# One block for the projection and the sampled stage, fox queries projected last, chunk loads spread over the fox pairs

### What does this kernel compute?

```python
def project(h, w_in, b_gate, b_forget):
    z = jnp.einsum('btd,dc->btc', h, w_in)
    q_n, k_c, v_c, k_s, v_s, k_w, v_w, g, q_f, k_f, v_f, f = jnp.split(z, splits, axis=-1)
    ...

def compress(k, pe, w1, w2):
    ...
    c = k[:, : n_chunks * CMP_STRIDE].reshape(B, n_chunks, CMP_STRIDE, G, Dh)
    blk = jnp.concatenate([c[:, i:i + n_cmp] for i in range(r)], axis=2)
    blk = blk + pe[None, None, :, None, :]
    flat = jnp.transpose(blk, (0, 1, 3, 2, 4)).reshape(B, n_cmp, G, CMP_BLOCK * Dh)
    return jax.nn.gelu(flat @ w1) @ w2

def mixer_sample(h, past_nsa, past_fox, past_logf, win_buf, ...):
    q_n, k_c, v_c, k_s, v_s, k_w, v_w, gates, q_f, k_f, v_f, logf = project(h, w_in, b_gate, b_forget)
    kc, vc, c_end, ovl, ksb, vsb = nsa_full_keys(cat(past_nsa[:, :, 0], k_c), cat(past_nsa[:, :, 1], v_c), ...)
    ...
    o_n, o_f = attend_block(t_pos, q_n, gates, q_f, ck[:, P:], kw, vw, w_pos, kc, vc, c_end, ovl, ksb, vsb, ...)
```

### What does the change do?

`build_a` writes into the same block as `build_b` and `build_c`. What the barrier ordered is now ordered by semaphores, made ahead of both: the new `projected` waits until all projected tiles are stored, and ScalarE and VectorE call it before their first copy into `chunksT`, GpSimd before it clears a part of it; TensorE waits for the scaled tiles whose banks it takes. In `PLAN` the fox queries come last. ScalarE issues `w1` at the start of the fox keys and values and one sequence of `chunks` after each of their four pairs. GpSimd loads the sampled fox queries after the projection and the new fox keys before its end.

```diff
--- before.py
+++ after.py
@@ -80,8 +80,8 @@
 
 
     loops = [dict(name="q_n", col=0, pairs=2, turn=False), dict(name="nsa_kv", col=512, pairs=2, turn=True),
-             dict(name="win_kv", col=1024, pairs=1, turn=True), dict(name="q_f", col=1304, pairs=2, turn=False),
-             dict(name="fox_kv", col=1816, pairs=4, turn=True)]
+             dict(name="win_kv", col=1024, pairs=1, turn=True), dict(name="fox_kv", col=1816, pairs=4, turn=True),
+             dict(name="q_f", col=1304, pairs=2, turn=False)]
     n = t = 0
     stored = [16, 16]
     for l in loops:
@@ -169,9 +169,11 @@
         chunk_loaded = [sem(f"chunk_loaded{n}") for n in range(2)]
 
         env = dict(locals())
-        build_a(nc, a, o, c, env)
         middle = root.enter_context(ExitStack())
         env["block"] = middle.enter_context(nc.Block())
+        env["z_copied"], env["turn_copied"], env["key_stored"] = sem("z_copied"), sem("turn_copied"), sem("key_stored")
+        env["zt_stored"], env["nat_stored"] = [sem(f"zt_stored{s}") for s in range(2)], [sem(f"nat_stored{s}") for s in range(2)]
+        build_a(nc, a, o, c, env)
         build_b(nc, a, o, c, env)
         with ExitStack() as ffn:
             with ExitStack() as later:
@@ -200,6 +202,13 @@
 
 TURN_BANKS = (0, 1, 2, 6, 7)
 EARLY = KD * N + 2 * 2 * PAGES * 2 * P
+
+
+def projected(eng, env):
+
+    for s in range(2):
+        eng.wait_ge(env["zt_stored"][s], 16 + 16 * (NZ // 2))
+        eng.wait_ge(env["nat_stored"][s], NAT_STORED[s])
 
 
 def early_tiles(nc, ctx):
@@ -288,7 +297,7 @@
         w_lo = sb("w_lo", [P, 2, KD, P], F32R)
         gf_bias = sb("gf_bias", [GF, 1])
         key_high, key_low = env["key_high"], env["key_low"]
-        key_high_set, key_low_set, key_stored = sem("key_high_set"), sem("key_low_set"), sem("key_stored")
+        key_high_set, key_low_set, key_stored = sem("key_high_set"), sem("key_low_set"), env["key_stored"]
         key_parts = env["key_parts"]
         x_loaded = [sem(f"x_loaded{t}") for t in range(QT + 1)]
         mix_gain_loaded, const_loaded, ident_loaded = sem("mix_gain_loaded"), sem("const_loaded"), sem("ident_loaded")
@@ -305,16 +314,13 @@
         w_high = sem("w_high")
         w_split = sem("w_split")
         z_done = sem("z_done")
-        z_copied = sem("z_copied")
-        zt_stored = [sem(f"zt_stored{s}") for s in range(2)]
+        z_copied, turn_copied, zt_stored, nat_stored = (env[k] for k in ("z_copied", "turn_copied", "zt_stored", "nat_stored"))
         turned = sem("turned")
-        turn_copied = sem("turn_copied")
-        nat_stored = [sem(f"nat_stored{s}") for s in range(2)]
         gf_stored = sem("gf_stored")
         win_moved = sem("win_moved")
 
         W = a["w_in"][0].rearrange("(k p) n -> p k n", p=P)
-        block = ctx.enter_context(nc.Block())
+        block = env["block"]
 
         @block.sync
         def _(sp):
@@ -373,9 +379,7 @@
                     sp.wait_ge(pages_loaded, 16)
                 if l is not PLAN[-1]:
                     load_lf(*LF_SEAM[l["name"]])
-            for s in range(2):
-                sp.wait_ge(zt_stored[s], 16 + 16 * (NZ // 2))
-                sp.wait_ge(nat_stored[s], NAT_STORED[s])
+            projected(sp, env)
             sp.wait_ge(gf_stored, 64)
 
         @block.gpsimd
@@ -442,8 +446,7 @@
                         g, p, e = h // R, h // 2, h % 2
                         pool.dma_start(q_nsa[g * DH:(g + 1) * DH, :, h * TS:(h + 1) * TS],
                                        zT[TILE["q_n"] + p, e * DH:(e + 1) * DH, T:N].rearrange("d (s t) -> d s t", t=TS)).then_inc(new_loaded, 16)
-                        pool.dma_start(q_fox[e * DH:(e + 1) * DH, :, p * 40 + e * TS:p * 40 + (e + 1) * TS],
-                                       zT[TILE["q_f"] + p, e * DH:(e + 1) * DH, T:N].rearrange("d (s t) -> d s t", t=TS)).then_inc(new_loaded, 16)
+                    pool.dma_start(k_new[:, 2:6, :], zT[TILE["fox_kv"]:TILE["fox_kv"] + 4, :, T:N].rearrange("n p t -> p n t")).then_inc(new_loaded, 16)
                     pool.dma_start(k_new[:, 0, :], zT[TILE["nsa_kv"] + 2, :, T:N]).then_inc(new_loaded, 16)
                     pool.dma_start(k_new[:, 1, :], zT[TILE["win_kv"], :, T:N]).then_inc(new_loaded, 16)
 
@@ -612,14 +615,12 @@
             nc.scalar.activation(lf_abs[:, :], lf_abs[:, :], ACT.Ln, bias=1.0).then_inc(head_act, 1)
             act.sem_inc(turn_copied, 2)
             for l in PLAN:
-                if l["name"] == "q_f":
-                    act.wait_ge(gf_stored, 64)
+                if l["name"] == "fox_kv":
                     for kv in range(2):
                         for half in range(2):
                             act.dma_start(w1[half * DH:(half + 1) * DH, kv], a["cmp_w1"][0, kv].rearrange("(t d) n -> d t n", d=DH)).then_inc(w1_loaded, 16)
+                    act.wait_ge(gf_stored, 64)
                     act.wait_ge(pages_loaded, 16)
-                    for b in range(4):
-                        load_sequence(act, a, pages, chunks, b, chunk_loaded[b // 2])
                 if not l["turn"]:
                     continue
 
@@ -656,6 +657,8 @@
                             key_parts_of(i * 2 + l["n0"] + 1, s)
                 for i in range(l["pairs"]):
                     pair(i, [s for s in range(2) if l["n0"] + 2 * i + s in KEY_TILES])
+                    if l["name"] == "fox_kv":
+                        load_sequence(act, a, pages, chunks, i, chunk_loaded[i // 2])
             act.wait_ge(key_stored, 64 * len(KEY_TILES))
 
         @block.vector
@@ -767,7 +770,7 @@
                         pair(i, ahead=n + 2 < NZ, keys=[s for s in range(2) if n + s in KEY_TILES])
 
 
-LF_SEAM = {"q_n": (0, 0), "nsa_kv": (0, 1), "win_kv": (1, 0), "q_f": (1, 1)}
+LF_SEAM = {"q_n": (0, 0), "nsa_kv": (0, 1), "win_kv": (1, 0), "fox_kv": (1, 1)}
 
 
 def loop(eng, count, body):
@@ -941,6 +944,7 @@
     ident, psum, sem, pages, w1, chunks = (env[k] for k in ("ident", "psum", "sem", "pages", "w1", "chunks"))
     pages_loaded, w1_loaded, chunk_loaded = (env[k] for k in ("pages_loaded", "w1_loaded", "chunk_loaded"))
     zT, oT_dram, kc_dram, vc_dram = (env[k] for k in ("zT", "oT_dram", "kc_dram", "vc_dram"))
+    z_copied, turn_copied = env["z_copied"], env["turn_copied"]
     lf_loaded, w2_loaded, cleared, setup_loaded, new_loaded = (env[k] for k in ("lf_loaded", "w2_loaded", "cleared", "setup_loaded", "new_loaded"))
     nsa_out_stored, fox_out_stored, filled, k_cmp, v_cmp = (env[k] for k in ("nsa_out_stored", "fox_out_stored", "filled", "k_cmp", "v_cmp"))
     lf_rows, q_nsa, q_fox, k_new, lf_new, gates, iota = (env["ahead"][k] for k in ("lf_rows", "q_nsa", "q_fox", "k_new", "lf_new", "gates", "iota"))
@@ -1095,11 +1099,18 @@
                     for q in range(SEQ4):
                         pool.dma_start(nsa_page[:, p, q, :], a["cache_nsa_kv"][0, bass.ds(ids[p, q], 1)].rearrange("o p a g d -> (o p) (a g d)")[:, 2 * P:4 * P]).then_inc(nsa_loaded[p // 4], 16)
 
-            pool.memset(chunksT[:, :, :, 4, :], 0.0).then_inc(cleared, 1)
-            pool.dma_start(k_new[:, 2:6, :], zT[TILE["fox_kv"]:TILE["fox_kv"] + 4, :, T:N].rearrange("n p t -> p n t")).then_inc(new_loaded, 16)
             pool.wait_ge(pages_loaded, 16)
             read_four(0)
+            pool.wait_ge(z_copied, NZ + 2)
+            projected(pool, env)
+            pool.wait_ge(env["key_stored"], 64 * len(KEY_TILES))
+            pool.memset(chunksT[:, :, :, 4, :], 0.0).then_inc(cleared, 1)
             load_nsa(0)
+            with nc.allow_non_contiguous_dma(reason="four tokens of a head"):
+                for h in range(H):
+                    p, e = h // 2, h % 2
+                    pool.dma_start(q_fox[e * DH:(e + 1) * DH, :, p * 40 + e * TS:p * 40 + (e + 1) * TS],
+                                   zT[TILE["q_f"] + p, e * DH:(e + 1) * DH, T:N].rearrange("d (s t) -> d s t", t=TS)).then_inc(new_loaded, 16)
             for r in range(RN):
                 four = slice(r * SEQ4, (r + 1) * SEQ4)
                 pool.dma_start(v_new[:, r, 0:P], nsa_kv_sample[0, four, :, 3].rearrange("s t g d -> (s t) (g d)")).then_inc(v_new_loaded, 16)
@@ -1134,6 +1145,10 @@
                 before = B.before[job]
                 if before is not None:
                     ENG[B.engine[before]].wait(pe, ("ev", before))
+                else:
+                    pe.wait_ge(z_copied, NZ + 1 if B.bank[job] < 3 else NZ + 2)
+                    if B.bank[job] >= 6:
+                        pe.wait_ge(turn_copied, 2 + 3 * NTURN)
                 return psum[:, B.bank[job], :]
 
             def wait_ev(job):
@@ -1444,6 +1460,7 @@
                 DVE.wait(act, (f"max_{kind}", r))
                 ACTS.done(nc.scalar.activation(s[:, :], s[:, :], ACT.Exp, bias=stat[:, at:at + 1], scale=1.0, accum_out=stat[:, at + 4:at + 5]), (f"exp_{kind}", r))
 
+            projected(act, env)
             for st in range(2):
                 for job, engine, _ in compress_jobs():
```

(1 more changed line is left out.)

### What did one profiled run look like?

The page is one execution under the profiler, slowest core; times in us unless marked ns, Lnnn a source line. Parts: engine busy times, 40 slices in busy tenths (PEclk is TensorE's granted clock), DMA queues, the critical chain, the costliest instruction groups (busy, mean ns, idle before and its releaser), DMA issues. The chain is left out here.

```text
span 1814.3 us, 35398 instructions
## 1 busy us (share of the span) xinstructions
PE 1720.4 (95%) x13557; PEld 1576.0 (87%) x13557; DVE 1008.4 (56%) x1892; ACT 724.4 (40%) x1439; POOL 300.9 (17%) x629
## 2 busy tenths in 40 slices
PE   8999999798897999999988999999999999999998
PEld 6999999676574888887867889999999999999998
DVE  4533342124354766666656567766666664666665
ACT  5101010222233777777766541233333332344343
POOL 3000015420503444353530000000000000000000
PEclk9999999899998999999998999999999999999999
DMA  5547976645999212120102232222222225131112
GB/s 142 189 131 190 227 223 118 198 141 176 307 327 283 71 40 68 28 79 24 72 1 82 94 122 71 72 83 94 71 71 71 96 81 218 62 123 48 45 46 102
DMA packets 146082, 212.63 MB, mean 117 GB/s; under 512 B 23994, under 2 KB 102249, under 8 KB 145859
## 3 DMA queue, kind: packets, MB, share of 16 engines
q1 hardware_dynamic: 114114, 143.36, 24.9%
q0 software_dynamic: 16480, 52.41, 9.6%
q10 hardware_dynamic: 15328, 14.72, 3.4%
HBM read 163.11 MB, written 51.49 MB: 118 GB/s over the span
## 5 line engine op out<-in xcount | busy, mean ns | idle before, releaser
L196 PE MATMUL psum<-h_parts,down_hi 128*128 128x352 f32 x528 | 171.6, 325 | 5.9 <-DVE h_parts L3316 4.3
L196 PE MATMUL psum<-x_hi,w_hi 128*128 128x352 f32 x528 | 170.6, 323 | 1.3 <-issue 1.3
L197 PE MATMUL psum<-h_parts,down_hi 128*128 128x352 f32 x528 | 170.5, 323 | 0.0
L198 PE MATMUL psum<-h_parts,down_lo 128*128 128x352 f32 x528 | 170.5, 323 | 0.0
L197 PE MATMUL psum<-x_lo,w_hi 128*128 128x352 f32 x528 | 170.4, 323 | 0.0
L198 PE MATMUL psum<-x_hi,w_lo 128*128 128x352 f32 x528 | 170.4, 323 | 0.0
L196 PE MATMUL psum<-hf_hi,op_hi 128*128 128x264 f32 x576 | 163.5, 284 | 0.6 <-DVE silu L3297 0.6
L198 PE MATMUL psum<-hf_hi,op_lo 128*128 128x264 f32 x576 | 163.5, 284 | 0.0
L197 PE MATMUL psum<-hf_lo,op_hi 128*128 128x264 f32 x576 | 163.3, 284 | 0.0
L2159 ACT ACTIVATE probs<-psum,neg_max 128x640 f32<-128x640 f32 (+7 forms) x192 | 139.8, 728 | 20.1 <-DVE neg_max L2302 10.6
L2083 PE MATMUL psum<-ident,probs 128*128 128x128 f32 x848 | 129.1, 277 | 5.8 <-ACT probs L2159 4.3
(11 more groups left out here) (456 smaller groups left out, 4254.7 us busy)
## 6 DMA issues: line engine op xcount, KB each, us to landing
fox_ring<-in_cache_fox_kv SPq DMA_DIRECT2D x128, 256.0 KB, 5.4
zT<-z_stage SPq DMA_DIRECT2D x22, 528.0 KB, 4.5
w_ring<-in_w_in POOLq DMA_DIRECT2D x22, 512.0 KB, 5.6
down_ring<-in_w_ffn_down SPq DMA_DIRECT2D x44, 256.0 KB, 2.7
raw<-in_w_ffn_gate SPq DMA_DIRECT2D x9, 1024.0 KB, 7.8
raw<-in_w_ffn_up SPq DMA_DIRECT2D x9, 1024.0 KB, 5.5
h_dram<-stage POOLq DMA_DIRECT2D x8, 1056.0 KB, 6.0
nsa_page<-in_cache_nsa_kv POOLq DMA_DIRECT2D x64, 128.0 KB, 6.3
```

Source lines behind the costliest of these rows:

```text
L196: nc.tensor.matmul(dst, w_hi, x_hi, start=start, stop=False, skip_group_check=onto)
L197: nc.tensor.matmul(dst, w_hi, x_lo, start=False, stop=False, skip_group_check=onto)
L198: return nc.tensor.matmul(dst, w_lo, x_hi, start=False, stop=stop, skip_group_check=onto)
```

### What were the times without the change?

| | before |
|---|---|
| time, median of 3 | 1817.66 us (1813.97 to 1817.69) |
| span of the profiled execution | 1814.3 us |
| PE busy | 1720.4 us (95%) |
| DVE busy | 1008.4 us (56%) |
| ACT busy | 724.4 us (40%) |
| POOL busy | 300.9 us (17%) |
| PE waits from 60 to 326 us, for the copies of turned tiles | 9.3 us |
| PE wait at the first compression transpose | 5.2 us |

### What was predicted before the run?

TensorE, busy 95% of the span, was taken as the limit, losing time at the seam. The seam's 4.3 us gain less 0.8 us for ScalarE gave 1817.66 - 3.5 = 1814.2 us, range 1809.5 to 1818.5 us.

### Did it help?

Run time went up by 0.79%.

The changed kernel takes 1831.31 us (median of 4 runs, 1828.02 to 1832.29) where the kernel before took 1815.82 us beside it. The ratio is 1.0079 with a 95% interval of 1.0061 to 1.0098: slower by 14 us, by that ratio. The profiled execution has a span of 1829.0 us, 14.7 us over the one of before.

A forecast was written before the change was run, and what follows sets the result against it.

The forecast's parts named there:

- The sign: Whole kernel against the one before: faster 0.46, within 0.2% (3.6 us) 0.43, slower 0.11.
- 0.8 us for ScalarE: First fox pair: about 0.8 us lost because ScalarE must do key parts and turns at once after issuing the compression weights.
- The rival that I named: Fox pairs: weight and chunk issues make ScalarE late by some 2.5 us at each of four turns, 1823 us; slower 0.11.
- The moved turn: Last fox pair: its turn moves between two products, making a tile 15.40 us instead of 11.54 us, 3.9 us.
- The seam: Last projection product to first product on compressed chunks: 6.5 + 8.2 us, with the moved turn 18.6 us against 22.9 us.
- the page loads start earlier and nothing needs them sooner: Later stages: they simply move forward, with no time added or taken off for it.
- 6.5 us: Seam: copies into the transposed chunks start about 6.5 us after the last product, following scaling, store, issue and waits.
- the median landing of 4.5 us: Seam: the last projected tile's store lands in the median 4.5 us, and the copies wait for it.
- from the last copy to the first product: End of the seam: about 0.8 us, after eight copies on each engine taking 7.4 us.

### Why was the prediction wrong?

**The sign and the time.** I forecast 1814.2 us, a small gain, in a range of 1809.5 to 1818.5 us; the kernel takes 1831.31 us, 0.8% slower than before. The main cause is the earlier issue of w1: ScalarE spends 19.4 us on four DMA issues, and now the first fox pair's key parts and turn wait behind them. With these four loads issued by GpSimd at the same moment, and nothing else altered, the changed kernel took 1821.80 us instead of 1831.31 us, so 9.5 us of the loss are theirs. The second cause is GpSimd's order at the seam, 4.3 us.

**The step that failed most: 0.8 us for ScalarE.** I saw that it would have to do the first fox pair's work (two sets of key parts, and the copies of the turned tiles) right behind these issues and priced that at 0.8 us; the trace shows 9.2 us. The issues end at 185.2 us and TensorE starts the turn at 188.9 us, which looks like time enough. What I left out is that the next DMA issues go into the same queue: the two key part issues behind w1 took 9.9 us, not 1.1 us, and the copies that TensorE waits for stand behind them in ScalarE's order. The wait was 8.4 us long; the granted clock fell to 0.50 in it, and the work behind it began at that clock, to which I put down the other 0.8 us. The trace of before could have told it. I wrote that ScalarE "then had free time" behind w1; in truth it went on issuing 32 chunk loads until 228.7 us, and the first of these took 9.3 us where most take 0.35 us. Nobody waited for it there. The rival that I named, ScalarE late at each of four turns, was a loss too (1823 us), but not of this form: only the first turn was late, and at the other three the eight chunk issues fitted in.

**The moved turn, right.** The turn of the last fox pair (its tiles transposed on TensorE and copied by ScalarE) now stands between two products. I gave it 3.9 us there, and tiles with a turn take 15.4 us in the changed kernel too, the first excepted.

**The seam, wrong by 6.3 us.** I had the first product on the chunks 14.7 us behind the last projection product; it came 21.0 us behind. I had counted TensorE, VectorE, ScalarE and one store, and no engine that must do something small in between. GpSimd clears a part of the chunk tile, and its order puts that behind a wait for the bias table, which takes 36 us to land, and 20 us of page number reads; before, the reads came after the clearing. In the prediction this was the sentence that the page loads start earlier and nothing needs them sooner, and it had no price. With GpSimd's waits for that table and for the window move put behind its first page loads the seam was 17.4 us and the time 1826.99 us, 4.3 us less. Of the 6.3 us, 3.6 us are thus GpSimd's. The other 2.7 us stayed in both runs without the barrier in which GpSimd was mended: the copies into the chunk tile began 8.2 and 9.6 us behind the product and not 6.5 us. Even where nothing held up the last store's issue, the copies came 6.6 us behind it, where I had counted the median landing of 4.5 us. One term was too large: from the last copy to the first product I took 0.8 us, and the trace of before shows 0.4 us.

**Not in the forecast: a low clock behind the seam.** The first 128 products on the chunks took 20.3 us instead of 17.2 us, with the granted clock at 0.50, 1.2 GHz, after a stretch of 4 us with 1.5 us of work. They took 17.2 us again when the clearing was early. The Trainium skill, TensorE: Matmul & The Clock Gate, "Part 1: The HAM clock gate", says that the clock stands at 1.2 or 2.4 GHz and falls when the array idles; the trace agrees, with 1.00 granted in that stretch and 0.50 between 352 and 356 us.

**What looked like a cause: SyncE's log rows.** These 16 loads took SyncE 41.6 us and held up the last stores, so that the last two tiles were scaled 4.3 us late. Issued behind the last store instead, they left the time at 1831.59 us: the copies began 5 us sooner and then waited 8.0 us for GpSimd. With GpSimd's order mended alone the seam was 17.4 us long, and with both mended it was 17.4 us too. So they are not what made the changed kernel slow. That they cost nothing is not shown: in the run with both mended, and with w1 spread over the four pairs, the copies began 1.4 us sooner behind the product, but GpSimd's page number reads took 36 us and the clearing came 3 us behind the first copy again.

**What the change is worth without its side effects.** With w1 spread over the four pairs, the log rows late and GpSimd's waits late, it takes 1817.48 us and the kernel before 1817.66 us: nothing that shows (ratio 0.9999, 0.9988 to 1.0010). With the barrier put back into that kernel the seam was 4.1 us longer and the time 1.6 us longer, which the intervals don't separate. Nor is that run the barrier alone: the log rows stood behind it, ahead of SyncE's next chunk loads, and TensorE waited 2.9 us for one of these.

### What carries over to other kernels?

Before DMA issues are moved to another place in an engine's order, list what that engine must do in the next 30 us and who waits for it, and count the issues behind them at a backed-up queue's price (here 9.9 us for two instead of 1.1 us). Look for that price in the trace you have: the mean of a long group hides it, the longest single issue shows it. When a barrier becomes semaphores, write down for each engine the last wait and the last slow work ahead of its first duty behind the seam, even for the idlest one: a 1.8 us clearing held the end of the seam for 3.6 us here. If one mended wait gives nothing, look for the second wait that ends just behind it before the theory is dropped.

### What did the runs show of the hardware that I had not expected?

The same four loads of w1 (4 MB) kept ScalarE in its queue for 19.4 us and GpSimd for 4.4 us, and a quarter of them, issued alone with time between, kept ScalarE for 0.6 to 1.0 us. So most of the 19.4 us looks like waiting for room in the queue and not like the cost of four issues; I didn't measure the queue itself. The Trainium skill, DMA: Bandwidth & Descriptors, "Issuing engines are not separate DMA queues", says that starting DMAs from several engines saves only the sequencer's time, usually small beside the transfer. The trace agrees: issued by ScalarE the four loads landed after a median of 20.8 us, issued by GpSimd after 19.2 us, so little but the sequencer's time was saved. But here that was 15 us of an engine on which TensorE waits.

The waits for a few kilobytes were as long as those for megabytes: SyncE spent 41.6 us on 16 log row loads of 4 KB while GpSimd's queue held its strided gathers, and 17.6 us on the same 16 when they came behind these. Not all of that is the queue. Each load is a read of a page number and an issue, and both were slow. These are the reads, in the changed kernel and with the log rows behind the last store (ns of one: shortest, median, longest; then the starts of the first and the last, us):

```profile
L246 SPq TENSOR_LOAD <-pages x16: 267/1422/2098, 284.9 to 326.9; - x16
```
```profile
L246 SPq TENSOR_LOAD <-pages x16: 264/269/567, 330.2 to 347.4; - x16
```

The median read took 1.42 us against 0.27 us, and the median issue 0.85 us against 0.34 us. That the gathers are what slows them is my reading of the times at which they run; no run took the gathers away.
